# Moving the operands of fp32r matmuls in SBUF: low weights 128 bytes further off, activation rows 1,024 bytes apart

### Which function is being tuned?

```python
def swiglu(u, w_gate, w_up, w_down):            # layers 0 and 1 of the first block, D_FF = 2816
    return (jax.nn.silu(u @ w_gate) * (u @ w_up)) @ w_down

def sq_relu_mlp(x, w1, w2):                     # both layers of the second block, D_FF_2 = 4096
    h = jax.nn.relu(x @ w1)
    return (h * h) @ w2
...
    u = rms_norm(h, g_ffn[layer])
    h = h + swiglu(u, w_gate[layer], w_up[layer], w_down[layer])
...
    h = h + sq_relu_mlp(rms_norm_2(h, mlp_norm[i]), mlp_w1[i], mlp_w2[i])
...
    return h[:, N_META:N_META + S]
```

### What does the change do?

A tile of 32 float32 columns (128 bytes a partition) is allocated between `whi` and `wlo`. In the stages named by the two tables the 256-token rows are written and read at `part * lo + base + inner + chunk * step` (in 4-byte columns): `U_ROWS` by the number of the norm (1 feeds `gu0`, 3 `gu1`, 7 `up3`), `A_ROWS` by the stage that writes the hidden layer (read by `dn0`, `dn1`, `dn3`). Before, all had base 0, inner 16, step 272, and `lo` 2176 (u) or 8704 (a). Stages of 272 tokens keep the old rows.

```diff
+U_ROWS = {1: (16, 0, 256, 2176), 3: (80, 0, 256, 2176), 7: (0, 16, 272, 2176)}
+A_ROWS = {'gu0': (16, 0, 256, 8608), 'gu1': (112, 0, 256, 8704), 'up3': (16, 0, 256, 8640)}
...
         whi = sb("whi", RING * UNIT, F32R)[:, :].rearrange("p (s n) -> p s n", s=RING)
+        sb("between_weights", 32)
         wlo = sb("wlo", RING * UNIT, F32R)[:, :].rearrange("p (s n) -> p s n", s=RING)
-        both_u = sb("uhi_ulo", 2 * DC * T, F32R)[:, :].rearrange("p (h c t) -> p h c t", h=2, t=T)
-        uhi, ulo = both_u[:, 0, :, :], both_u[:, 1, :, :]
+        u_t = sb("uhi_ulo", 2 * DC * T, F32R)
+        uhi, ulo = (u_t[:, i * DC * T:(i + 1) * DC * T].rearrange("p (c t) -> p c t", t=T) for i in range(2))
...
-        def hidden_at(t, at, cols):
-            w = cols.stop - cols.start
+        def first_rows(t, layout, chunks):
+
+            base, inner, step, lo = layout
+            two = t[:, 0:2 * lo].rearrange("p (h x) -> p h x", h=2)[:, :, base:base + chunks * step]
+            return two.rearrange("p h (c t) -> p h c t", t=step)[:, :, :, inner:inner + SEQ]
...
+        def u_part(k, part, m, cols):
+
+            if k in U_ROWS and cols == FIRST:
+                return u_rows(k)[:, part, m, :]
+            return (uhi, ulo)[part][:, m, cols]
...
+        def hidden_at(name, part, at, cols):
+            base, inner, step, lo = A_ROWS[name] if name in A_ROWS else (0, cols.start, T, FC2 * T)
+            w, first = cols.stop - cols.start, part * lo + base + inner + at.c * step
...
-                pe.matmul(dst, hi, both[:, :, c0 + i, FIRST], start=first and i == 0, stop=end, skip_group_check=True)
-                mm = pe.matmul(dst[:, 0:SEQ], lo, both[:, 0, c0 + i, FIRST], start=False, stop=end, skip_group_check=True)
+                pe.matmul(dst, hi, both[:, :, c0 + i, :], start=first and i == 0, stop=end, skip_group_check=True)
+                mm = pe.matmul(dst[:, 0:SEQ], lo, both[:, 0, c0 + i, :], start=False, stop=end, skip_group_check=True)
...
-            act.activation(uhi[:, m, cols], h[:, m, cols], ACT.Copy, scale=u_gain(k, name, m)).then_inc(u_hi, 1)
+            act.activation(u_part(k, 0, m, cols), h[:, m, cols], ACT.Copy, scale=u_gain(k, name, m)).then_inc(u_hi, 1)
...
-                            wide_mm(pe, n0 + (j * per + u), bank[(b0 + j).mod(4)][:, :], both, u * DC, min(DC, kc - u * DC), u == 0, u == per - 1,
+                            wide_mm(pe, n0 + (j * per + u), bank[(b0 + j).mod(4)][:, :], a_rows(HIDDEN[name]), u * DC, min(DC, kc - u * DC), u == 0, u == per - 1,
...
-                        wide_mm(pe, n0 + j, bank[(b0 + j).mod(4)][:, :], both_u, 0, DC, True, True, x)
+                        wide_mm(pe, n0 + j, bank[(b0 + j).mod(4)][:, :], u_rows(norm), 0, DC, True, True, x)
```

More of the change, by code:

```diff
@@ L180, in program @@
         whi = sb("whi", RING * UNIT, F32R)[:, :].rearrange("p (s n) -> p s n", s=RING)
+        sb("between_weights", 32)
         wlo = sb("wlo", RING * UNIT, F32R)[:, :].rearrange("p (s n) -> p s n", s=RING)
-        both_u = sb("uhi_ulo", 2 * DC * T, F32R)[:, :].rearrange("p (h c t) -> p h c t", h=2, t=T)
-        uhi, ulo = both_u[:, 0, :, :], both_u[:, 1, :, :]
+        u_t = sb("uhi_ulo", 2 * DC * T, F32R)
+        uhi, ulo = (u_t[:, i * DC * T:(i + 1) * DC * T].rearrange("p (c t) -> p c t", t=T) for i in range(2))
         both_t = sb("ahi_alo", 2 * FC2 * T, F32R)
         ahi_t, alo_t = both_t[:, 0:FC2 * T], both_t[:, FC2 * T:2 * FC2 * T]
-        both = both_t[:, :].rearrange("p (h c t) -> p h c t", h=2, t=T)
         ahi = ahi_t.rearrange("p (c t) -> p c t", t=T)
@@ L277, in chunk_at, with u_rows, a_rows @@
             return scr[:, bass.ds(at.it * (at.m * T) + (first + at.c * T + cols.start), w)]
-        def hidden_at(t, at, cols):
-            w = cols.stop - cols.start
+        def first_rows(t, layout, chunks):
+            base, inner, step, lo = layout
+            two = t[:, 0:2 * lo].rearrange("p (h x) -> p h x", h=2)[:, :, base:base + chunks * step]
+            return two.rearrange("p h (c t) -> p h c t", t=step)[:, :, :, inner:inner + SEQ]
+        def u_rows(k):
+            return first_rows(u_t, U_ROWS[k], DC)
+        def u_part(k, part, m, cols):
+            if k in U_ROWS and cols == FIRST:
+                return u_rows(k)[:, part, m, :]
+            return (uhi, ulo)[part][:, m, cols]
+        def a_rows(name):
+            return first_rows(both_t, A_ROWS[name], FC2 if name == "up3" else FC1)
+        def hidden_at(name, part, at, cols):
+            base, inner, step, lo = A_ROWS[name] if name in A_ROWS else (0, cols.start, T, FC2 * T)
+            w, first = cols.stop - cols.start, part * lo + base + inner + at.c * step
             if at.it is None:
-                return t[:, at.c * T + cols.start:at.c * T + cols.stop]
-            return t[:, bass.ds(at.it * (at.m * T) + (at.c * T + cols.start), w)]
+                return both_t[:, first:first + w]
+            return both_t[:, bass.ds(at.it * (at.m * step) + first, w)]
         bank = [ctx.enter_context(nc.psum_tensor(f"bank{i}", [P, 512], F32)) for i in range(8)]
@@ L442, in norm_dve @@
             dve.wait_ge(u_hi, 8 * k + m + 1)
-            dve.scalar_tensor_tensor(out=ulo[:, m, cols], in0=h[:, m, cols], scalar=u_gain(k, name, m),
-                                     in1=uhi[:, m, cols].bitcast(F32), op0=ALU.mult,
+            dve.scalar_tensor_tensor(out=u_part(k, 1, m, cols), in0=h[:, m, cols], scalar=u_gain(k, name, m),
+                                     in1=u_part(k, 0, m, cols).bitcast(F32), op0=ALU.mult,
                                      op1=ALU.subtract).then_inc(u_lo, 1)
@@ L515, in x2_dve @@
                                      op0=ALU.mult, op1=ALU.mult).then_inc(x2_done, 1)
+        HIDDEN = {"dn0": "gu0", "dn1": "gu1", "dn3": "up3"}
         def resid_pe(pe, name, kc, cols, x, wide=False):
@@ L610, in hi @@
                 act.wait_ge(evac, (c.times(2) + (BSTART[name] + 2)).value())
-                act.activation(hidden_at(ahi_t, c, cols), mval[:, j % 2, cols], ACT.Copy).then_inc(a_hi, 1)
+                act.activation(hidden_at(name, 0, c, cols), mval[:, j % 2, cols], ACT.Copy).then_inc(a_hi, 1)
             def pair(g):
@@ L663, in swiglu_pool @@
                     pool.wait_ge(a_hi, (i + 1).value())
-                    pool.tensor_tensor(hidden_at(alo_t, At(j, it, 2), cols), mval[:, j, cols],
-                                       hidden_at(ahi_t, At(j, it, 2), cols).bitcast(F32), ALU.subtract).then_inc(a_lo, 1)
+                    pool.tensor_tensor(hidden_at(name, 1, At(j, it, 2), cols), mval[:, j, cols],
+                                       hidden_at(name, 0, At(j, it, 2), cols).bitcast(F32), ALU.subtract).then_inc(a_lo, 1)
         def sqrelu_pe(pe, name, cols, norm, wide=False):
@@ L676, in sqrelu_act @@
                     act.wait_ge(evac, (b0 + (j + 1)).value())
-                    act.activation(hidden_at(ahi_t, At(j, it, 4), cols), gate[:, j % 2, cols], ACT.Square).then_inc(a_hi, 1)
+                    act.activation(hidden_at(name, 0, At(j, it, 4), cols), gate[:, j % 2, cols], ACT.Square).then_inc(a_hi, 1)
         def sqrelu_wide_act(act, name, cols):
@@ L682, in hi @@
                 act.wait_ge(evac, (c + (BSTART[name] + 1)).value())
-                act.activation(hidden_at(ahi_t, c, cols), gate[:, j % 2, cols], ACT.Square).then_inc(a_hi, 1)
+                act.activation(hidden_at(name, 0, c, cols), gate[:, j % 2, cols], ACT.Square).then_inc(a_hi, 1)
             def group(g, it):
@@ L725, in sqrelu_pool @@
                     pool.wait_ge(a_hi, (i + 1).value())
-                    pool.tensor_tensor(hidden_at(alo_t, At(j, it, 4), cols), mval[:, j % 2, cols],
-                                       hidden_at(ahi_t, At(j, it, 4), cols).bitcast(F32), ALU.subtract).then_inc(a_lo, 1)
+                    pool.tensor_tensor(hidden_at(name, 1, At(j, it, 4), cols), mval[:, j % 2, cols],
+                                       hidden_at(name, 0, At(j, it, 4), cols).bitcast(F32), ALU.subtract).then_inc(a_lo, 1)
         VFIRST = {"sv": 0, "bv": 4, "dv": 12, "fv": 14}
```

### Where does the old version spend its time?

How to read it: one execution, slowest core, us unless ns; L and a number is a source line. 1 busy time by engine, 2 the same in 40 slices (tenths; PEclk the granted TensorE clock), 3 DMA queues, 4 the chain that set the end, 5 groups by cost and what they waited for, 6 DMA issues and landing times.

```text
span 1260.3 us, 25346 instructions
## 1 busy us (share of the span) xinstructions
PE 1242.8 (99%) x8630; PEld 1126.9 (89%) x8630; DVE 885.1 (70%) x1558; ACT 768.3 (61%) x1487; POOL 447.9 (36%) x413
## 2 busy tenths in 40 slices
PE   8999999999999999999999899999999999999998
PEld 8988888888988988888889699999999889888887
DVE  5687887776576678778799975555447666877654
ACT  6566777765455677776566864444446776655433
POOL 2011477731000177761133037760001220688200
PEclk9999999999999999999999999999999999999999
DMA  7542566566655456667555055565556443666664
GB/s 263 186 138 83 180 192 194 186 217 203 219 174 160 147 186 184 192 179 234 166 168 150 26 162 182 174 181 179 173 162 196 152 131 105 185 193 186 206 192 154
DMA packets 65904, 218.65 MB, mean 173 GB/s; under 512 B 9168, under 2 KB 13472, under 8 KB 65696
## 3 DMA queue, kind: packets, MB, share of 16 engines
q1 hardware_dynamic: 63488, 210.99, 54.6%
q10 hardware_dynamic: 2336, 6.58, 1.7%
HBM read 214.04 MB, written 1.08 MB: 171 GB/s over the span
## 4 chain that ended last, share of the span: by engine, by line
PE 70%; DVE 11%; issue 8%; POOL 6%; ACT 4%; DMA 1%; SPq 0%; POOLq 0%; ACTq 0%; DVEq 0%
PE bank L377 19%; PE bank L361 11%; PE bank L363 10%; PE bank L362 10%; PE bank L378 10%; DVE wlo L345 3%; POOL scratch L660 3%; DVE uhi_ulo L443 1%; POOL ahi_alo L664 1%; POOL scratch L662 1%; PE bank L1034 1%; ACT whi L340 1%; PE bank L1019 1%; DVE scratch L652 1%; ACT ahi_alo L611 1%
## 5 line engine op out<-in xcount | busy, mean ns | idle before, releaser
L345 DVE TENSOR_TENSOR wlo<-raw,whi 128x1024 fp32r<-128x1024 f32 x390 | 502.2, 1299 | 161.1 <-ACT whi L340 159.9
L340 ACT ACTIVATE whi<-raw 128x1024 fp32r<-128x1024 f32 x390 | 406.7, 1047 | 176.8 <-PE bank L378 92.0
L377 PE MATMUL bank<-uhi_ulo,whi 128*128 128x512 f32 x960 | 336.5, 394 | 0.8 <-DVE uhi_ulo L443 0.7
L378 PE MATMUL bank<-uhi_ulo,wlo 128*128 128x256 f32 x960 | 269.2, 280 | 0.0
L361 PE MATMUL bank<-uhi_ulo,whi 128*128 128x272 f32 (+1 forms) x808 | 238.6, 295 | 2.2 <-DVE wlo L345 2.1
L363 PE MATMUL bank<-uhi_ulo,wlo 128*128 128x272 f32 (+1 forms) x808 | 231.1, 286 | 0.0
L362 PE MATMUL bank<-uhi_ulo,whi 128*128 128x272 f32 (+1 forms) x808 | 230.3, 285 | 0.0
L377 PEld LDWEIGHTS bank<-uhi_ulo,whi 128*128 128x128 f32 x960 | 180.2, 188 | 42.5 <-DVE uhi_ulo L443 1.7
L377 PE MATMUL bank<-ahi_alo,whi 128*128 128x512 f32 x608 | 212.4, 393 | 0.0
L378 PEld LDWEIGHTS bank<-uhi_ulo,wlo 128*128 128x128 f32 x960 | 180.4, 188 | 0.1
L378 PE MATMUL bank<-ahi_alo,wlo 128*128 128x256 f32 x608 | 170.5, 280 | 0.0
(11 more groups left out here) (319 smaller groups left out, 1784.0 us busy)
## 6 DMA issues: line engine op xcount, KB each, us to landing
raw<-stream SPq DMA_DIRECT2D x390, 512.0 KB, 3.7
scratch<-decay ACTq DMA_DIRECT2D x8, 416.0 KB, 3.6
scratch<-relh ACTq DMA_DIRECT2D x8, 384.0 KB, 3.6
scratch<-scratch SPq DMA_DIRECT2D x60, 34.0 KB, 2.6
constants<-consts SPq DMA_DIRECT2D x1, 1300.0 KB, 10.8
h<-xT SPq DMA_DIRECT2D x4, 256.0 KB, 4.5
out<-h SPq DMA_DIRECT2D x8, 128.0 KB, 3.8
raw<-stream SPq DMA_DIRECT2D x2, 256.0 KB, 4.7
```

The source lines that it names most:

```text
L340: act.activation(whi[:, s, 0:w], raw[:, s, 0:w], ACT.Copy).then_inc(w_hi, 1)
L345: dve.tensor_tensor(wlo[:, s, 0:w], raw[:, s, 0:w], whi[:, s, 0:w].bitcast(F32), ALU.subtract).then_inc(w_lo, 1)
L377: pe.matmul(dst, hi, both[:, :, c0 + i, FIRST], start=first and i == 0, stop=end, skip_group_check=True)
L378: mm = pe.matmul(dst[:, 0:SEQ], lo, both[:, 0, c0 + i, FIRST], start=False, stop=end, skip_group_check=True)
```

### What were the times without the change?

| | |
|---|---|
| time, median of 3 runs | 1262.85 us (1262.64 to 1263.06) |
| profiled execution, span | 1260.3 us |
| PE busy | 1242.8 us (99%), 8630 matmuls |
| PE weight loads busy | 1126.9 us (89%) |
| VectorE / ScalarE / GpSimd busy | 885.1 (70%) / 768.3 (61%) / 447.9 us (36%) |
| HBM read | 214.04 MB |
| mean granted TensorE clock | 0.997 |

### What did the forecast say?

TensorE was taken to bound the kernel where the change acts; 1,312 pairs at 8 ns gave 10.5 us less, about 1252 us, and a lean towards less gain made it 1254 us, 8 times in 10 between 1237 and 1266 us.

### Did it help?

The kernel needs nearly the same time, 0.44% more.

The changed kernel takes 1267.59 us (median of 5 runs, 1266.48 to 1268.97) against 1262.64 us before (5 runs, 1261.86 to 1263.06): ratio 1.0044, 95% interval 1.0032 to 1.0055. It is slower by 5 us between the medians (0.39%; the ratio above, which isn't simply that of the medians, says 0.44%).

The account below looks back on a forecast made before the run.

Parts of the forecast that it names:

- where the change can act: In the three 256-token feed-forward blocks TensorE is busy for a whole window, so only the pace of the matmuls can change.
- reading the spread between pairs as a price list of offsets: Pairs whose activations move: all chunks fixed at the best offset gain about 8 ns a pair, 1,312 pairs, 10.5 us.
- the strongest way to the other side: Constant-offset rows all meet 0.36 us a pair: 16 us more, 1279 us; slower by over 0.2%: chance 0.16.

### Why was the prediction wrong?

The forecast was 1254 us (1237 to 1266); measured were 1267.59 us against 1262.64 us before, a ratio of 1.0044 (1.0032 to 1.0055), about 5 us slower.

**The cause.** The step of 1,024 bytes is a multiple of the 512 bytes between weight tiles, so in the five stages with new rows every chunk now stands at the same offset to its tiles (the place of the row relative to the tile, modulo 512 bytes); with 1,088 bytes the offset wandered through eight values. With a repeating offset TensorE's pairs (the 512-column and the 256-column matmul of a chunk, from start to start) fall into a rhythm that repeats after one pair or after three, and that was mostly slower than the one over eight or more chunks before: 353.3 ns a pair in four of the five changed stages and 351.1 in the fifth, against 349.0 to 349.2. Over the six feed-forward stages of 256 tokens, from the first matmul to the last of each, that is 4.74 us more, nearly all of the 5 us.

Three runs carry this. With the 128 bytes between the weights alone the kernel took 1262.75 against 1262.45 us, no difference. With the new rows alone it took 1267.91 against 1262.45 us, the whole slowdown. And with all of the change kept but the steps (1,056, 1,040 and 1,088 bytes in four stages, so that the offset wanders again, and 1,536 in the fifth) it took 1263.01 against 1262.07 us, and the four stages stood at 349.2 to 350.0 ns. It isn't about rows being packed: rows 1,536 bytes apart, which repeat modulo 512 as well, ran in two stages at 351.1 and 353.3 ns, as with 1,024. What in the chip makes these rhythms slower stays open, and so does whether steps that repeat after two or four chunks do the same.

**Right: where the change can act.** Apart from the waits for the input at a block's start, TensorE has no waits in these stages, so only the pace of matmuls could move. After the change a window of 100 us is still full, at a granted clock of 1.00 (the 2.4 GHz level), and holds 569 matmuls instead of 575.

**The step that failed: reading the spread between pairs as a price list of offsets.** Eight chunks at eight offsets took 344 to 358 ns, and the forecast gave the time of the best to all 1,312 moved pairs: 8 ns each, 10.5 us less. The 8 ns themselves came from starts rounded to 10 ns and from a count of matmuls that took in those cut by the window's edges: in whole nanoseconds the best chunk took 344 and the mean was 349.2, so 5 ns and 7 us. But the sign was wrong too, because a chunk's time isn't the price of its own offset. Offset 64 cost 344 ns when it came once in eight chunks; when all chunks of that stage had it, with the weights where they were, the pairs cost 349, 356 and 355 ns in turn, 353.3 on average. What came before a pair belongs to its time. The trace before could have shown it: in `dn0`, which goes through 22 chunks eight times, chunk 0 has the same offset as chunks 8 and 16. The first time it follows chunk 7 of the stage ahead, as chunk 8 follows chunk 7, and its pair took 344 ns; the other seven times it follows chunk 21, and its pair took 349 or 350 ns, where those of 8 and 16 took 344 or 345 throughout. What the prediction named as the strongest way to the other side, all pairs at the poor 0.36 us, had the direction and made the same mistake in its size (16 us for 5): it took one chunk's time for that of all.

**Not in the sum: a repeating rhythm has several paces.** In 39 stages with repeating offsets, over eight profiles, the pairs ran at a mean of 353.3 ns in 30, at 351.1 in 5, at 348.9 in 3 and at 346.7 in one; never between. The offset doesn't fix which: with all rows at offset 320, two stages ran at 348.9 ns in one execution and at 353.3 in another of the same kernel, and executions of it took 1265.68 to 1269.22 us. In that kernel the pace changed only across the waits for input at the start of a block. In three blocks and two executions the first six pairs always ran in the quicker rhythm (345 to 351 ns); after the waits one block of the six kept it and five ran at 353.3, and the second stage of a block kept the pace of the first. The changed kernel showed the same five paces in both of its profiles. What in these waits picks the pace stays open. Stages with wandering offsets, in all kernels profiled, stayed between 349.0 and 350.0 ns.

**A note on the pages.** In the Trainium skill, the page "SBUF — State Buffer" (Who interferes with whom) gives TensorE (PE) one read port for the moving operand and an independent one for the weights, and says that "PE and ACT never wait on anyone." The section is about engines that work at the same time and doesn't speak of addresses; whoever takes it to cover placement would leave the time at 1262.6 us. The measurement doesn't bear that out: with the rows moved the same pairs took 353.3 ns in place of 349.2. That weight reads and row reads get in each other's way is the obvious reading, since the 128 bytes between the weights alone changed which chunk is quick. But those 128 bytes moved everything behind them too, and with them in place which chunk is quick also differed from stage to stage. No run here had the weight reads without the row reads, so it isn't shown.

### What carries over to other kernels?

A spread in time between neighbouring instructions is no price list: before fixing all of them at the setting of the quickest, run the setting once, since what is quick among others may be slow among its like (here 344 ns among others, 353.3 among its like). Where rows stream against weight tiles, keep an odd piece in the step (here 16 to 64 bytes beyond a multiple of the tile's 512) unless a run shows that the repeating layout is quicker, and repeat that run. The stake was 5 us of 1262 here. A run in which every stage has a layout of its own gives as many comparisons as there are stages, at a resolution of a nanosecond a pair.

### What did the hardware show that was not expected?

- The pace of float32r matmuls without any wait depends on where their operands lie in SBUF, and with a repeating offset also on how the stage was entered: 346.7 to 353.3 ns a pair, at the same granted clock. In the kernel before, the time of each chunk repeats to about a nanosecond from unit to unit; in the stage with a step of 1,040 bytes the pattern repeats only after three units (24 pairs), with up to 12 ns between the times of one chunk.
- With repeating offsets the mean paces come in steps: three pairs take about 1060, 1053, 1047 or 1040 ns (three times the pace), some 6.7 ns apart, which is 16 cycles at 2.4 GHz.
- Two executions of one kernel can differ by such a step in a whole stage: 4.4 ns a pair in `gu0` and `dn0` of the kernel with all rows at offset 320, 528 pairs, 2.3 us.
- Even the quickest pace seen, 346.7 ns, is 26.7 ns above the 320 ns that 768 columns would take at one a cycle of 2.4 GHz. Where the rest goes, no run here shows.
